# A bidirectional encoder layer: the mLSTM's piece of a step moved between the PV matmuls and the second scores

## Chip, cores and metric

One Trainium2 chip, 8 cores; each core computes one of the eight batch elements with the same program. The metric is the device time in microseconds of the slowest core.

## The reference

One layer on x of 8 x 4096 x 1024, with a conditioning vector that gives shifts, scales and gates:

```python
h = modulate(rms_norm(x, norm_mix_g[l]), sh1, sc1)
proj = h @ w_in[l]
q_a, k_a, v_a, qk_m, v_m, o_m, gates = jnp.split(proj, splits, axis=-1)
y_attn = axial_gqa_attention(q_a, k_a, v_a, ...)      # 8 heads of 64, 2 kv heads, full softmax over 4096
y_mem = bidirectional_mlstm(qk_m, v_m, o_m, gates, ...)  # 4 heads of 128, forward and backward
mix = jnp.concatenate([y_attn, y_mem], axis=-1) @ w_out[l]
x = x + g1[:, None, :] * mix
h = modulate(rms_norm(x, norm_ffn_g[l]), sh2, sc2)
x = x + g2[:, None, :] * ((jax.nn.silu(h @ w_gate[l]) * (h @ w_up[l])) @ w_down[l])
return rms_norm(x, final_norm_g)
```

Attention takes exp(q k / 8) over all keys, multiplies by v and divides by the row sum. The mLSTM is a linear recurrence in chunks, once forward and once backward over the sequence.

## The kernel before

The program has no scheduler at run time: each of the five engines gets its list of instructions, in an order that is written out in Python, and semaphores hold them together. There are three stages: the input projection (to about 490 us), attention together with the mLSTM (to about 1500 us), and the output projection with the FFN.

The change touches only the list of TensorE (PE) in the second stage. Its function is `pe_stage2`. A block of scores g (0 to 1023) belongs to a tile of 128 keys and to 512 queries of two heads. `scores(g)` (line 909) is two matmuls of 64 rows, one for each head, each 512 columns wide, into the two banks of slot g % 2. There are only two slots, so `scores(g)` first waits for exp(g-2) (`act_exp` at g - 1). ScalarE (ACT) takes the exponential of both banks in one instruction of 128 x 1024 (line 1066) into one of six PT buffers. `weigh(g)` (line 928) is eight matmuls of 65 columns that multiply PT with V and the ones behind it; two weighs make the sixteen PV matmuls of a step. A step T issues scores 2T+3, weigh 2T, weigh 2T+1, scores 2T+4, and from step 3 on a piece of other work. There are 512 steps.

Which piece a step has, `fill_at(T)` says. With t = T - 4, up to t = 480, three steps form a group: "both" (item I = t // 3), "none", "third" (item I). Behind that every step is a "third".

- "both" I: the second half of item I-1 (lines 973 to 978, up to four matmuls of 129 columns: the output of a chunk) and the first half of item I (951, 953, 955: chunk scores, forward state, backward state). The backward state runs one head ahead of the output, so items 0 to 31 have line 955 alone, items 32 to 127 all (seven matmuls), items 128 to 159 all but 955.
- "third" I: what the table `third` holds for I, if anything: eight transposes of K for the backward (line 996, kt_b, 16 of them) or forward state (line 1002, kt_f, 16), eight transposes of the finished output (line 1007, yt, 16), four transposes of the attention's output (line 894, turn_o, 31), eight matmuls of 512 columns for a row of the conditioning (line 118, ada_row, 8), or four small fp32 ones (line 124, ada_col, 8). 95 in all, of which 92 lie at or before step 484.

Since item I's "third" comes one step before item I+1's "both", a both has the third's work before it wherever the table holds an entry for I. Counted over the table, of the full boths (32 to 127) 30 have none before them, 18 have a turn_o; of the shorter ones 20 have none and 6 a turn_o; of items 0 to 31, 5 follow a turn_o. 47 thirds up to step 484 are kt_b, kt_f or yt. 17 of the boths from 32 on that have nothing or a turn_o before them begin a group of eight chunks (I % 8 == 0) and have up to five wait instructions in a row ahead of line 951 (transposed K, loaded inputs, the buffer's last reader).

Pieces write PSUM banks 5 and 7; VectorE reads them and GpSimd scales the states, for the piece one group (three steps) later. VectorE, GpSimd and the DMA queue of SyncE walk through the same steps with lists of their own (`dve_stage2`, `pool_stage2`, `sp_stage2`). From step 495 on, `first_proj` adds one matmul of the output projection at the end of each step.

Of the kernel before, what the change touches and what calls it, by code (L numbers as in the profile page):

```python
# [22 lines left out]
def build():  # L23
# [38 lines left out]
    with ExitStack() as es:  # L62
# [53 lines left out]
        def pe_ada_row(n, wbuf, bank):  # L116
            for k in range(8):
                mm = pe.matmul(bank[0:1, :], cond[:, k:k + 1], wbuf[:, k, :], start=(k == 0), stop=(k == 7))  # L118
            mm.then_inc(ada_row, 1)

        def pe_ada_col(n, bank):
            pe.wait_ge(ada_mrow, n + 1)
            for q in range(4):
                mm = pe.matmul(bank[:, q:q + 1], mrow[0:1, q * 128:(q + 1) * 128], ones_f[0:1, 0:1], start=True, stop=True)
            mm.then_inc(ada_col, 1)
# [15 lines left out]
        with ExitStack() as pm:  # L141
# [469 lines left out]
            with ExitStack() as p2:  # L611
# [68 lines left out]
                def fill_at(T):  # L680
                    t = T - T0
                    if t < 3 * NI:
                        return ("both", "none", "third")[t % 3], t // 3
                    if t == 3 * NI:
                        return "both", NI
                    return "third", NI + t - 3 * NI - 1

                store_at = {}
                for o in range(31):
                    T = 16 * (o + 1) + 4  # L690
# [26 lines left out]
                def wait_second_read(I):  # L717
                    if I >= 32:
                        pe.wait_ge(dve_raw, min(I, NI - 1) - 31)
                    elif I >= 0:  # L720
                        wait_first_read(I)


                def wait_item_read(I):
                    kind, n = third.get(I, ("", 0))
                    if kind in ("kt_b", "kt_f"):
                        pe.wait_ge(dve_kt, kt_place[(kind, n)] + 1)
                    elif kind == "yt":
                        pe.wait_ge(dve_y4, n + 1)
                    elif kind == "turn_o":  # L730
                        pe.wait_ge(dve_yst, n + 1)
                    elif kind == "ada_row":
                        pe.wait_ge(ada_mrow, n + 1)
                    elif kind == "ada_col":
                        pe.wait_ge(ada_mod, n + 1)
                    else:
                        wait_second_read(I)
# [153 lines left out]
                def turn_o(o, bank):  # L891
                    pe.wait_ge(dve_ytok, o + 1)
                    for qs in range(4):
                        tr = pe.transpose(bank[:, qs * 128:(qs + 1) * 128], ytok[o % 2][:, qs].rearrange("p e d -> p (e d)"), ident[:])
                    tr.then_inc(pe_oT, 1)

                def pe_stage2():

                    def scores(g):
                        qb, pr, kt, sl = g // 128, (g // 32) % 4, g % 32, g % 2  # L900
                        if g >= 2 * NS:
                            return
                        if g % 128 == 0:
                            pe.wait_ge(q_in[qb % 2], 16 * (qb // 2 + 1))
                        if g >= 2:
                            pe.wait_ge(act_exp, g - 1)
                        for e in range(2):
                            hp = e * 64
                            mm = pe.matmul(ps[2 * sl + e][:, :], KT[hp:hp + 64, kt * 128:(kt + 1) * 128], q_t[qb % 2][hp:hp + 64, pr, :], start=True, stop=True)  # L909
                        mm.then_inc(pe_S, 1)  # L910


                    def weigh(g):
                        kt, o = g % 32, g // 32
                        if g == 0:
                            pe.wait_ge(pool_vone, 1)
                            pe.wait_ge(act_fm, 12 * NB)
                            pe.wait_ge(pool_kv, 2 * NT)
                        if g >= 2 * NS - 2:
                            pe.wait_ge(act_exp, g + 1)  # L920
                        for e in range(2):
                            if kt == 0 and o:
                                pe.wait_ge(dve_osb, 2 * o - 1 + e)
                            if g == 0 and e == 1:
                                pe.wait_ge(act_gate, 5)
                                pe.wait_ge(dve_gate, 2)
                            for qs in range(4):
                                mm = pe.matmul(ps[4 + 2 * e][:, qs * 65:(qs + 1) * 65], PT[g % 6][:, e * 512 + qs * 128:e * 512 + (qs + 1) * 128],  # L928
                                               Vaug[:, kt, e, :], start=(kt == 0 and qs == 0), stop=(kt == 31), skip_group_check=True)
                        mm.then_inc(pe_PV, 1)  # L930
# [50 lines left out]
                    def third_step(I):  # L981
                        if I not in third:
                            return
                        kind, n = third[I]
                        FB, FBb = FBs[(I - 1) % 2], FBbs[(I - 1) % 2]
                        if I <= NI:
                            wait_second_read(I - 1)
                        else:
                            wait_item_read(I - 2)
                        if I < 0:  # L990
                            pe.wait_ge(act_gate, 5)
                            pe.wait_ge(dve_gate, 2)
                        if kind == "kt_b":
                            pe.wait_ge(bw_in[n % 3], 32 * (n // 3 + 1))
                            for ci in range(8):
                                tr = pe.transpose(FBb[:, ci * 128:(ci + 1) * 128], Kb[n % 3][:, ci * 128:(ci + 1) * 128], ident[:])
                            tr.then_inc(pe_kt, 1)
                        elif kind == "kt_f":
                            og = n - 4
                            pe.wait_ge(out_in[og % 3], 48 * (og // 3 + 1))  # L1000
                            for ci in range(8):
                                tr = pe.transpose(FBb[:, ci * 128:(ci + 1) * 128], QK[og % 3][:, 1, ci * 128:(ci + 1) * 128], ident[:])
                            tr.then_inc(pe_kt, 1)
                        elif kind == "yt":
                            pe.wait_ge(dve_fin, 10 * n + 10)
                            for ci in range(8):
                                tr = pe.transpose(FBb[:, ci * 128:(ci + 1) * 128], hn[:, ci, :], ident[:])
                            tr.then_inc(pe_yt, 1)
                        elif kind == "turn_o":
                            turn_o(n, FBb)  # L1010
                        elif kind == "ada_row":
                            pe.wait_ge(wa2_in, 64 * (n - 3))
                            pe_ada_row(n, wa2, FB)
                        else:
                            pe_ada_col(n, FB)


                    def first_proj(m):
                        hf_, k = m // 8, m % 8
                        if m == 0:  # L1020
                            pe.wait_ge(wo_in, 64)
                            pe.wait_ge(mb_in, 16)
                            pe.wait_ge(dve_y4, 16)
                        if m == 8:
                            pe.wait_ge(dve_yst, 31)
                        mm = pe.matmul(ps[7 - 2 * hf_][:, :], mb[:, k, 0:128], wo[:, k, hf_ * 512:(hf_ + 1) * 512], start=(k == 0), stop=(k == 7))
                        if k == 7:
                            mm.then_inc(pe_o, 1)
# [14 lines left out]
                    for T in range(NS):  # L1043
                        scores(2 * T + 3)
                        weigh(2 * T)
                        weigh(2 * T + 1)
                        scores(2 * T + 4)
                        if T >= T0 - 1:
                            kind, I = fill_at(T)
                            if kind == "both":  # L1050
                                if I:
                                    second_step(I - 1)
                                if I < NI:
                                    first_step(I)
                            elif kind == "third":
                                third_step(I)
                        if FP <= T < FP + 16:
                            first_proj(T - FP)

# [589 lines left out]
```

## Time and profile before

| | us |
|---|---|
| median of 3 runs | 2550.7 |
| lowest and highest run | 2550.2, 2859.67 |
| the profiled execution | 2561.04 |
| its span on its slowest core (5) | 2559.4 |
| span of the fastest core (2) | 2534.6 |
| mean granted clock of core 5 | 0.976 |

The profile is one execution, read on its slowest core. Times in the rows are from the start of the span. A row of the timeline joins the same instructions in a run; its second figure is from the first start to the last end, and a bracket gives the idle time of the engine before it and what ended it. The start of a matmul is exact, its end is modelled, and matmuls overlap.

### The profile page before, as it was taken

What the parts mean: (1) busy time and instruction counts of PE and PEld (TensorE: products, weight loads), DVE (VectorE), ACT (ScalarE), POOL (GpSimd) and SP (SyncE); (2) the same over time, 40 slices, a digit from 0 to 9 for tenths busy, and PEclk for the clock granted to TensorE, in tenths of its full rate; (3) what the DMA queues carried; (4) which work ended last, traced back from release to release, by engine and by line L of the source; (5) the groups of instructions that cost most, each with busy time, mean ns of one, the idle gap of its engine ahead of it and who ended that gap; (6) DMA issues with size and microseconds to landing.
All of it is one profiled execution on the core that took longest, in us unless ns stands there. A gap on an engine that the chain in (4) does not pass through costs nothing.

```text
span 2559.4 us, 53353 instructions; the slowest of 8 cores (2534.6 to 2559.4 us)
## 1 busy us (share of the span) xinstructions
PE 2286.6 (89%) x19094; PEld 1186.5 (46%) x19094; DVE 1052.4 (41%) x1988; ACT 1359.6 (53%) x1739; POOL 446.8 (17%) x724
## 2 busy tenths in 40 slices
PE   3899999877788888887888789999999999999996
PEld 1444444444455555454555444444444444444442
DVE  1765665211245555555544332424242414251522
ACT  0345544699899899998999951212121212121210
POOL 1333332101133332232221200101010101010100
PEclk8999999999999999999999999999999999999998
DMA  9633331502454453453321164343535352525251
GB/s 168 150 80 83 95 97 42 124 18 51 65 98 85 78 89 76 58 81 83 76 51 39 41 153 147 107 148 112 152 108 156 104 160 100 164 96 168 90 141 41
DMA packets 135343, 254.32 MB, mean 99 GB/s; under 512 B 17520, under 2 KB 53616, under 8 KB 133872
## 3 DMA queue, kind: packets, MB, share of 16 engines
q1 hardware_dynamic: 116096, 196.24, 27.6%
q0 software_dynamic: 18992, 54.67, 12.1%
q8 instruction: 161, 2.64, 0.4%
q14 instruction: 94, 0.77, 0.1%
HBM read 242.55 MB, written 57.71 MB: 117 GB/s over the span
## 4 chain that ended last, share of the span: by engine, by line
PE 58%; ACT 29%; issue 7%; DVE 2%; DMA 2%; ACTq 1%; another core or an unknown queue 0%; POOL 0%; SPq 0%; DVEq 0%; POOLq 0%
ACT s_PT L1066 27%; PE psall L1424 12%; PE psall L1430 12%; PE psall L1397 12%; PE psall L367 5%; PE psall L1376 4%; PE psall L385 2%; PE psall L909 2%; PE psall L398 2%; PE psall L374 2%; PE psall L928 1%; DMA s_xt<-x 1%; PE psall L403 1%; PE psall L118 1%; ACTq L1065 1%
## 5 line engine op out<-in xcount | busy, mean ns | idle before, releaser
L1066 ACT ACTIVATE s_PT<-psall 128x1024 bf16<-128x1024 f32 x1024 | 947.0, 1092 | 54.2 <-PE psall L909 46.9
L909 PE MATMUL psall<-s_q_t,s_KT 64*128 64x512 bf16 x2048 | 408.2, 392 | 155.5 <-ACT s_PT L1066 143.7
L928 PE MATMUL psall<-s_Vaug,s_PT 128*128 128x65 bf16 x8192 | 348.7, 196 | 15.3 <-issue 14.2
L1476 ACT ACTIVATE s_sg<-psall 128x512 f32<-128x512 f32 x176 | 104.9, 596 | 469.8 <-PE psall L1424 469.8
L928 PEld LDWEIGHTS psall<-s_Vaug,s_PT 128*128 128x128 bf16 x8192 | 285.6, 99 | 132.0 <-issue 131.8
L1424 PE MATMUL psall<-s_KT,s_wgt 128*128 128x512 bf16 x1408 | 334.3, 380 | 2.6 <-ACT s_KT L1463 2.6
L1430 PE MATMUL psall<-s_KT,s_wut 128*128 128x512 bf16 x1408 | 333.9, 380 | 0.0
L1397 PE MATMUL psall<-s_wdT,s_hid 128*128 128x512 bf16 x1408 | 309.8, 379 | 0.9 <-DVE s_hid L1544 0.9
L1544 DVE TENSOR_TENSOR s_hid<-s_sg,psall 128x512 bf16<-128x512 f32 x176 | 120.9, 687 | 456.7 <-PE psall L1430 456.7
L909 PEld LDWEIGHTS psall<-s_q_t,s_KT 64*128 64x128 bf16 x2048 | 111.2, 93 | 292.8 <-issue 254.0
L1424 PEld LDWEIGHTS psall<-s_KT,s_wgt 128*128 128x128 bf16 x1408 | 138.0, 98 | 169.6 <-issue 4.5
L1430 PEld LDWEIGHTS psall<-s_KT,s_wut 128*128 128x128 bf16 x1408 | 138.1, 98 | 167.4 <-issue 2.2
L1397 PEld LDWEIGHTS psall<-s_wdT,s_hid 128*128 128x128 bf16 x1408 | 137.4, 98 | 165.7 <-issue 1.4
L852 POOL TENSOR_SCALAR s_Cf<-s_Pf,s_EG 128x129 bf16<-128x129 f32 x124 | 89.2, 719 | 527.3 <-DVE s_Pf L1133 473.4
L367 PE MATMUL psall<-s_hT,s_win 128*128 128x512 bf16 x768 | 171.9, 380 | 3.7 <-ACT s_so_st L505 3.7
L1150 DVE COPY s_Hraw<-psall 128x258 f32<-128x258 f32 x128 | 54.5, 426 | 191.8 <-PE psall L978 176.3
L1331 POOL TENSOR_SCALAR s_ss<-s_ss 128x1 f32<-128x1 f32 x32 | 6.2, 195 | 676.5 <-ACT s_junk L1456 676.5
L367 PEld LDWEIGHTS psall<-s_hT,s_win 128*128 128x128 bf16 x768 | 74.8, 98 | 93.4 <-issue 8.5
L1376 PE MATMUL psall<-s_wo,s_mb 128*128 128x512 bf16 x496 | 111.9, 379 | 1.6 <-DVE s_Osb L1090 1.6
L1456 ACT ACTIVATE s_junk<-s_x 128x1024 bf16<-128x1024 f32 x32 | 33.9, 1058 | 142.0 <-DVE s_x L1494 142.0
L1143 DVE SCALAR_TENSOR_TENSOR s_Pb<-s_Pb,s_EG,psall 128x129 f32<-128x129 f32 x120 | 41.6, 346 | 93.8 <-PE psall L955 93.8
L385 PE MATMUL psall<-s_raw,s_Dg 128*128 128x512 bf16 x320 | 74.7, 378 | 5.1 <-DVE s_v_st L553 3.9
(176 smaller groups left out, 2405.1 us busy)
## 6 DMA issues: line engine op xcount, KB each, us to landing
s_wgt<-wg_s SPq DMA_DIRECT2D x176, 256.0 KB, 3.0
s_wut<-wu_s SPq DMA_DIRECT2D x176, 256.0 KB, 2.9
s_xt<-x SPq DMA_DIRECT2D x62, 512.0 KB, 6.9
s_xt<-w_ada POOLq DMA_DIRECT2D x32, 256.0 KB, 6.5
s_QK<-qk_s SPq DMA_DIRECT2D x32, 256.0 KB, 7.0
s_mb<-mix_s SPq DMA_DIRECT2D x8, 1024.0 KB, 5.4
out<-s_Osb POOLq DMA_DIRECT2D x16, 512.0 KB, 3.0
out<-s_x2b POOLq DMA_DIRECT2D x16, 512.0 KB, 3.0
```

Source lines behind the costliest of these rows:

```text
L367: mm = pe.matmul(ps[4 + n % 2][:, :], win[:, k, FMC + f * 128:FMC + (f + 1) * 128], hT[tb % 2][:, k, :], start=(k == 0), stop=(k == 7))
L385: mm = pe.matmul(ps[6 + m % 2][:, :], Dg[:, f, k5, :], raw[b % 2][:, f, k5:k5 + 512], start=(k5 == 0), stop=(k5 == 4))
L852: pool.tensor_scalar(Cf[:, (i + 1) % 4, :], Pf[i % 2][:], EG[:, 0, i, j:j + 1], 0.0, op0=ALU.mult, op1=ALU.add).then_inc(pool_cf, 1)
L909: mm = pe.matmul(ps[2 * sl + e][:, :], KT[hp:hp + 64, kt * 128:(kt + 1) * 128], q_t[qb % 2][hp:hp + 64, pr, :], start=True, stop=True)
L928: mm = pe.matmul(ps[4 + 2 * e][:, qs * 65:(qs + 1) * 65], PT[g % 6][:, e * 512 + qs * 128:e * 512 + (qs + 1) * 128], Vaug[:, kt, e, :], st ...
L1066: act.activation(out=PT[g % 6][:], in_=psall[:, sl * 1024:(sl + 1) * 1024], func=AF.Exp, scale=0.125).then_inc(act_exp, 1)
L1376: mm = pe.matmul(ps[bank][:, :], mb[:, k, ti * 128:(ti + 1) * 128], wo[:, k, hf_ * 512:(hf_ + 1) * 512], start=(k == 0), stop=(k == 7))
L1397: mm = pe.matmul(ps[4 + hf_][:, :], hid[:, j, ti * 128:(ti + 1) * 128], wdT[:, j, hf_ * 512:(hf_ + 1) * 512], start=(j == 0), stop=(j == N ...
L1424: mm = pe.matmul(bg[:, :], wgt[n % 4][:, k * 128:(k + 1) * 128], h2T[:, k, :], start=(k == 0), stop=(k == 7))
L1430: mm = pe.matmul(bu[:, :], wut[n % 4][:, k * 128:(k + 1) * 128], h2T[:, k, :], start=(k == 0), stop=(k == 7))
L1476: act.activation(out=sg[n % 2][:], in_=ps[2 * (j % 2)][:, :], func=AF.Silu).then_inc(act_sg, 1)
L1544: dve.tensor_tensor(out=hid[:, j, :], in0=sg[n % 2][:], in1=ps[2 * (j % 2) + 1][:, :], op=ALU.mult).then_inc(dve_hid, 1)
```

## The change

In each step of `pe_stage2` the call `scores(2 * T + 4)` moves from before the piece to behind it. A step so issues scores 2T+3, the sixteen PV matmuls, the piece, scores 2T+4 (and, from step 495, the matmul of `first_proj` last, as before). Nothing else is changed: the instructions, their waits and the lists of the other engines stay.

```diff
                         scores(2 * T + 3)
                         weigh(2 * T)
                         weigh(2 * T + 1)
-                        scores(2 * T + 4)
                         if T >= T0 - 1:
                             kind, I = fill_at(T)
                             if kind == "both":
...
                                     first_step(I)
                             elif kind == "third":
                                 third_step(I)
+                        scores(2 * T + 4)
                         if FP <= T < FP + 16:
                             first_proj(T - FP)
```

## Rows read from the trace of the kernel before

**Rows 1.** The page's first part: busy time of each engine over the span
```profile
PE 2286.6 (89%) x19094; PEld 1186.5 (46%) x19094; DVE 1052.4 (41%) x1988; ACT 1359.6 (53%) x1739; POOL 446.8 (17%) x724
```
**Rows 2.** Busy time by stretches: PE, PEld, DVE, ACT, POOL, clock, DMA share, GB/s
```profile
600.00:700.00 100.00, 76.76 (x1077) 44.59 (x1073) 17.99 (x42) 91.79 (x101) 12.46 (x29) 0.97 0.38 65
...
1000.00:1100.00 100.00, 80.88 (x1153) 49.16 (x1154) 50.55 (x123) 91.30 (x100) 28.55 (x43) 0.93 0.52 66
1200.00:1300.00 100.00, 84.54 (x1273) 51.67 (x1271) 53.27 (x126) 99.89 (x110) 30.05 (x43) 1.00 0.31 64
490.00:1500.00 1010.00, 830.24 (x11804) 497.94 (x11805) 431.36 (x1025) 949.05 (x1030) 243.91 (x385) 0.97 0.38 72
```
**Rows 3.** The source view of the exponentials, line 1066, from 498 to 1500 us
```profile
L1066 ACT ACTIVATE s_PT<-psall x1017: 1018/1112/1140, 497.8 to 1491.0; 128x1024 bf16<-128x1024 f32 x170
...
  PE psall L909: 46.6, 46
...
  PE psall L909: 143.1, 309
```
**Rows 4.** The timeline of ACT: a train of exponentials
```profile
900.73 7.54 ACT L1066 ACTIVATE s_PT<-psall 128x1024 bf16<-128x1024 f32 x8
```
**Rows 5.** The timeline of PE around an ada row
```profile
640.78 0.39 PE L909 MATMUL psall<-s_q_t,s_KT 64*128 64x512 bf16 x2
641.10 1.89 PE L118 MATMUL psall<-s_xt,s_cond 128*1 128x512 bf16 x8
642.92 0.39 PE L909 MATMUL psall<-s_q_t,s_KT 64*128 64x512 bf16 x2
```
**Rows 6.** The timeline of ACT behind the ada row and the ada column
```profile
643.46 5.61 ACT L1066 ACTIVATE s_PT<-psall 128x1024 bf16<-128x1024 f32 x6 [1.00 <-PE psall L909]
649.23 4.69 ACT L1066 ACTIVATE s_PT<-psall 128x1024 bf16<-128x1024 f32 x5 [0.16 <-PE psall L909]
```
**Rows 7.** The timeline of PE around an ada column
```profile
647.39 0.39 PE L909 MATMUL psall<-s_q_t,s_KT 64*128 64x512 bf16 x2
647.71 1.05 PE L124 MATMUL psall<-s_ones_f,s_mrow 1*128 1x1 f32 x8
648.69 0.39 PE L909 MATMUL psall<-s_q_t,s_KT 64*128 64x512 bf16 x2
```
**Rows 8.** The timeline of PE: a step with a full both
```profile
902.00 0.39 PE L909 MATMUL psall<-s_q_t,s_KT 64*128 64x512 bf16 x2 [0.52 <-ACT s_PT L1066]
902.33 0.67 PE L928 MATMUL psall<-s_Vaug,s_PT 128*128 128x65 bf16 x16
902.92 0.39 PE L909 MATMUL psall<-s_q_t,s_KT 64*128 64x512 bf16 x2
903.25 0.23 PE L973 MATMUL psall<-s_Vo,s_Sm 128*128 128x129 bf16 x1
...
903.60 0.22 PE L955 MATMUL psall<-s_Vb,s_Ktb 128*128 128x129 bf16 x1
903.84 0.39 PE L909 MATMUL psall<-s_q_t,s_KT 64*128 64x512 bf16 x2
```
**Rows 9.** PV matmuls by line, 500 to 1500 us
```profile
L928 PE MATMUL psall<-s_Vaug,s_PT 128*128 128x65 bf16 x8128 | 345.3, 196 | 15.3 <-issue 14.2 <-DVE s_Osb L1090 0.7 <-ACT s_PT L1066 0.4
```
**Rows 10.** The timeline of PE: a both that begins a group of eight
```profile
880.31 0.22 PE L951 MATMUL psall<-s_QK 128*128 128x128 bf16 x1 [0.18 <-issue]
...
880.42 0.22 PE L955 MATMUL psall<-s_Vb,s_Ktb 128*128 128x129 bf16 x1
880.57 0.39 PE L909 MATMUL psall<-s_q_t,s_KT 64*128 64x512 bf16 x2
```
**Rows 11.** The timeline of PE: eight transposes
```profile
906.91 0.62 PE L996 MATMUL psall<-s_ident,s_Kb 128*128 128x128 bf16 x8
```
**Rows 12.** Behind a halt of PE: PE's and ACT's timeline
```profile
863.63 0.21 PE L928 MATMUL psall<-s_Vaug,s_PT 128*128 128x65 bf16 x1 [4.75 <-issue]
864.55 1.94 ACT L1066 ACTIVATE s_PT<-psall 128x1024 bf16<-128x1024 f32 x2 [4.94 <-PE psall L909]
```
**Rows 13.** Busy time in a stretch at the lower clock, columns as in rows 2
```profile
917.00:919.50 2.50, 2.50 (x29) 1.75 (x27) 1.17 (x2) 1.78 (x2) 0.00 (x0) 0.51 0.03 7
```

## The prediction

> **What bounds the kernel now.** I first looked at the page's busy shares. TensorE (PE) looks like the fullest engine, at 89% [rows 1], but the share is an average over stages. The change only touches the attention stage, from about 490 to 1500 us, so the next view is the table by stretches of 100 us [rows 2]. There the reader is to compare the ACT column with the PE column: between 1200 and 1300 us ScalarE (ACT) is busy for 99.89 of 100 us and PE for 84.54. Between 1000 and 1100, where the granted clock is 0.93 (a mean of its two levels, 2.4 and 1.2 GHz), ACT too drops to 91.30. So ACT bounds this stage wherever nothing disturbs it, and the rest is time in which ACT waited. The source view of its exponentials [rows 3] gives the size: 46.6 us of waiting for the scores of L909, in only 46 places. In the other direction PE waited 143.1 us in 309 places for an exponential, which costs nothing by itself. The timeline of ACT [rows 4] gives the price of one exponential in a full train: eight in 7.54 us, the last of them 1.14 us long, so (7.54 - 1.14)/7 = 0.915 us from one to the next, and 1024 x 0.915 = 937 us, against some 1001 us that the stage takes.
>
> So the question is not how much work PE has, but how late a pair of scores may come before ACT runs dry.
>
> **The slack of a pair of scores.** The PSUM banks of scores g are free when exp(g-2) has ended, and exp(g) cannot start before scores g are there. Two readings agree on the slack.
> First, duration: in a train an exponential takes up to 1140 ns, the shortest takes 1018 [rows 3]. In the train an exponential starts early and its end is held back by the one before it; that is 1.14 - 1.02 = 0.12 us of spare time.
> Second, the two pieces that are too long already. After the eight matmuls L118 of an ada row, the scores start at 642.92 where the pattern (640.78 + 0.915 = 641.70) wanted them: 1.22 late [rows 5]. ACT was idle 1.00 before the exponential at 643.46 [rows 6]; with the shorter 1.02 that follows, one end lies 2.02 after the other, 1.10 more than 0.915. After the ada column, scores at 648.69 stand against 647.39 + 0.915 = 648.31, 0.38 late [rows 7]; ACT was idle 0.16 [rows 6], so 0.16 + 1.02 - 0.915 = 0.27 lost. 1.22 - 1.10 and 0.38 - 0.27 are 0.12 and 0.11. A pair of scores may come 0.12 us late for nothing; each further microsecond is lost whole, because ACT never catches up.
>
> **How a step fits today.** [rows 8] show a step with the full piece: scores 2T+3 at 902.00, sixteen PV matmuls at 902.33, scores 2T+4 at 902.92, the piece from 903.25 (its seventh matmul at 903.60), the next step's scores at 903.84. The first two scores lie 0.92 apart, exactly one exponential: PE has no spare time between them, and the only wait of PE, 0.52 us in a step without a piece (the bracket at 902.00), stands behind the second scores. The piece lives in that 0.52. The change moves it into the part of the step that has no room.
>
> **The price of a piece, p.** In the new order the second scores come later by: last PV to first matmul of the piece, about 0.03 (the spacing of the PV matmuls, (0.67 - 0.20)/15, 0.20 being the mean of one, [rows 9]), plus the piece's own length between first and last start, plus last matmul to scores, 0.15 (880.42 to 880.57, [rows 10]), less the 0.12 that lie today between the last PV (902.33 + 0.67 - 0.20 = 902.80) and the scores (902.92). That is length + 0.06. A piece then costs p - 0.12.
> - Full "both" (items 32 to 127, seven matmuls): 0.35 + 0.06 = 0.41, loss 0.29.
> - "both" of items 128 to 159 (no backward state, six): 0.35, loss 0.23.
> - "both" of items 0 to 31 (one matmul): 0.06, nothing; the slack hides it.
> - Eight transposes (kt_b, kt_f, yt): 0.62 - 0.22 = 0.40 from first to last start [rows 11], p 0.46, loss 0.34.
> - Four transposes (turn_o): p about 0.24, loss 0.12.
> - ada row: 1.89 - 0.38 + 0.31 (last start 642.61 to scores 642.92) + 0.03 - 0.12 = 1.73, loss 1.61; today 1.10, so 0.51 more.
> - ada column: 1.05 - 0.25 + 0.18 + 0.03 - 0.12 = 0.89, loss 0.77; today 0.27, so 0.50 more.
>
> **Neighbours share a loss.** A lost stretch delays all later exponentials, but the first scores of the next step wait for exp(2T+3), which is not late. PE so runs ahead in the next step by what was lost, and a piece there costs only what it exceeds the one before. Since "both" follows "third" directly, such a pair costs the larger p less 0.12.
>
> **The sum.** Counting the planner's table up to step 484: 30 full boths with no third before them, 30 x 0.29 = 8.7; 20 six-matmul boths alone, x 0.23 = 4.6; turn_o, 18 before full boths x 0.29, 6 before the shorter x 0.23, 5 before items under 32 x 0.12, together 7.2; 47 kt and yt x 0.34 = 16.0; ada, 8 x 0.51 + 8 x 0.50 = 8.1. That is 44.6.
>
> Waits inside a piece now stand ahead of scores. In every eighth both PE stops between the second half and L951 (0.18 "issue", [rows 10]) for waits that are long satisfied: five wait instructions in a row. 17 boths x 0.25 is at most 4.2. At best they vanish, if they are passed while the sixteen PV matmuls still run. I take 2, nearer the middle since neither end has a row in the new place. No other engine's list is changed and no DMA is moved: SP and POOL keep their order, DVE and POOL get the piece's semaphores 0.32 us earlier. Behind the piece's waits stand now the second scores, and for these waits ACT.
>
> Against it: where PE is behind already, order costs nothing. That is after the halts of several microseconds in which PE had nothing to run (4.75 us at 863.63, ACT idle 4.94, [rows 12]) and in the stretches at 1.2 GHz, granted clock 0.51 at 917 to 919.5 [rows 13]. From the stage's mean clock of 0.97 these last some 61 us ((1 - 0.97) x 2 x 1010, [rows 2]). That is 6% of the stage, and with the halts about 9%: -4. And a change between the 64-row scores and 128-row matmuls costs about 0.1 (scores to next matmul 0.32, of which 0.21 is streaming by the spacing 1.51/7 of the L118 matmuls); the new order has two such changes less per piece, worth 0.2 us where PE is the bound, another -2.
> Sum: 44.6 + 2 - 4 - 2 = +41 us. The profiled execution took 2561.0 (span 2559.4), so 2602; the median of the runs is 2550.7, ten lower, and the disturbances that make this difference are not touched: 2550.7 + 41 = 2592. That is +1.6%, and about 2% is what a measurement of this kernel can tell from no change.
>
> The Trainium skill, "TensorEngine Tiling (Array Packing)", Key Properties, says that a change of tiling mode drains TensorE. The 0.1 us between scores and other matmuls agree with it. By that rule the new order saves two drains in a step with a piece and should be the quicker one (a rival, below).
>
> **Rivals.**
> *Nothing is lost (12%).* If the piece runs in the shadow of the PV matmuls, or the second scores are not the late ones. For it: 0.12 slack is a small number from two readings. Against: both places where scores were late lost all but that. Time 2551 to 2570.
> *Fewer mode changes win (4%).* If PE were the true bound in steps with a piece, each would save two changes of 0.1: 255 steps x 0.2 = 51 us, 2500. For it: PE has no gap from 902.00 to 903.84 [rows 8]. Against: ACT is at 99.89 of 100 us. It decides from the point at which ACT waits for PE in an ordinary piece step. By the Trainium skill's rule on mode changes (same page and section) that would be the result; the trace agrees that such a change costs 0.1 us, but does not show it on ACT's path.
> *Waits come out in the open (18%).* The piece starts 0.32 earlier after its step's start, while results of DVE and POOL that it needs may not. Today 0.52 us of room swallow such lateness, afterwards none. If a third of the 160 boths and the thirds pay 0.3 more: about 85 x 0.3 = 25, so 2592 + 25 = 2617.
> *The clock falls more often (4%).* The longer period leaves PE emptier; at the lower clock ACT is idle for 2.50 - 1.78 = 0.72 of 2.50 us [rows 13], so eight more such stretches of 7 us cost 8 x 7 x 0.29 = 16, giving 2608. Against: between 600 and 700 us PE is emptier still (76.76 of 100 us) at 0.97 [rows 2].
>
> **How the numbers follow.** The forecast has 62%, own range 2575 to 2608. The range for 8 in 10 cuts the lower half of "nothing" and the far ends: 2563 to 2618. Over 2% slower begins at 2602: the last two rivals and a tenth of the forecast, 0.28. Faster by 2%: 0.03. Within: 0.69.
>
> **What would show it.** Right: the second scores of a full both start 1.3 us after the first instead of 0.92; ACT shows some 0.2 us of idle (the loss less the 0.10 by which the next exponential's 1.02 exceeds 0.915) before even exponentials in about 140 places, its wait for L909 rises by some 25 to 35 us while its span in the stage rises by 41; in steps without a piece nothing changes; items under 32 cost nothing; ada rows lose 1.6. The clock column and the stages before 490 and after 1530 stay. Wrong: ACT idle unchanged; or a piece's price other than length + 0.06; or a second loss in the both behind a third.

## The result and the profile after

The changed kernel takes 2601.8 us in the median of 5 runs (2594.9 at the lowest), against 2556.5 for the kernel before over its 5 runs. The ratio is 1.0188, 95% interval 1.0154 to 1.0222, so it is slower by 1.5 to 2.2%. The ratio is taken without the runs in which the cores of one die show a lower granted clock and the time is longer (2720.94 us here, 2859.67 for the kernel before). The profiled execution took 2601.79 us, 40.75 more than that of before. Throughout, "lost" means: the end of an exponential comes later behind the end of the one before it than the 0.915 us of a full train.

First the page's row of the exponentials, after (busy, mean ns of one, idle before them and its releaser).

```profile
L1066 ACT ACTIVATE s_PT<-psall 128x1024 bf16<-128x1024 f32 x1024 | 962.0, 1041 | 79.4 <-PE psall L909 69.3
```

Then the source view of line 1066 in the longer stage, after, which answers to [rows 3], and the stage as one stretch, after, which answers to the last line of [rows 2] (PE, PEld, DVE, ACT, POOL, clock, DMA share, GB/s).

```profile
L1066 ACT ACTIVATE s_PT<-psall x1018: 1017/1030/1139, 498.2 to 1532.1; 128x1024 bf16<-128x1024 f32 x170
...
  PE psall L909: 69.3, 106
```

```profile
490.00:1540.00 1050.00, 811.17 (x11802) 487.49 (x11803) 430.21 (x1024) 964.95 (x1033) 243.87 (x385) 0.98 0.36 69
```

The reader is to see three things. The last exponential of the view starts at 1532.1 instead of 1491.0: the whole 41 us lie in this stage. Only about half of the loss shows as idle time with a releaser (69.3 less 46.6, 23 us, in 106 places instead of 46); another 16 us are in ACT's busy column (964.95 against 949.05). An exponential behind a gap counts 1.02 us and not 0.915, which makes some 6 us in 60 more places, and a loss of up to 0.105 us leaves no gap at all. The clock column has not fallen (0.98).

The median exponential lasts 1030 ns instead of 1112. This looks like spare time used up, but it is not: behind every gap the durations start at 1.02 us and grow by about 0.013 with each exponential (1.018, 1.030, 1.042, 1.055, 1.067 in this execution), until they stand at 1.14. There are more gaps now, so fewer exponentials have come that far. The transposes of the attention's output show that the slack is there all the same, PE first and then ACT (each exponential asked for by itself), after.

```profile
965.42 0.39 PE L909 MATMUL psall<-s_q_t,s_KT 64*128 64x512 bf16 x2 [0.52 <-ACT s_PT L1066]
...
966.57 0.39 PE L909 MATMUL psall<-s_q_t,s_KT 64*128 64x512 bf16 x2
```

```profile
966.04 1.07 ACT L1066 ACTIVATE s_PT<-psall 128x1024 bf16<-128x1024 f32 x1
967.11 1.02 ACT L1066 ACTIVATE s_PT<-psall 128x1024 bf16<-128x1024 f32 x1
```

The second scores come 1.15 us after the first, 0.23 late. The exponential before them lasts 1.07 us, which would leave 0.05 of spare time. Yet only (967.11 + 1.02) - (966.04 + 1.07) - 0.915 = 0.11 are lost, so 0.12 were free. Over all eight cores a K transpose costs 0.34 whether the exponential before it lasts 1.02 or 1.07.

Now a step with the full piece, after: PE's timeline, to be laid beside [rows 8].

```profile
713.74 0.39 PE L909 MATMUL psall<-s_q_t,s_KT 64*128 64x512 bf16 x2 [0.52 <-ACT s_PT L1066]
714.06 0.66 PE L928 MATMUL psall<-s_Vaug,s_PT 128*128 128x65 bf16 x16
714.56 0.22 PE L973 MATMUL psall<-s_Vo,s_Sm 128*128 128x129 bf16 x1
...
714.90 0.22 PE L955 MATMUL psall<-s_Vb,s_Ktb 128*128 128x129 bf16 x1
715.05 0.91 PE L909 MATMUL psall<-s_q_t,s_KT 64*128 64x512 bf16 x4
...
716.77 0.39 PE L909 MATMUL psall<-s_q_t,s_KT 64*128 64x512 bf16 x2 [0.21 <-ACT s_PT L1066]
```

And ACT in the same stretch, after.

```profile
715.60 1.94 ACT L1066 ACTIVATE s_PT<-psall 128x1024 bf16<-128x1024 f32 x2 [0.18 <-PE psall L909]
```

The second scores start at 715.05, 1.31 us after the first instead of 0.92. The exponential behind them starts at 715.60 after an idle 0.18; by the arithmetic of the ada rows, 0.18 + 1.02 - 0.915 = 0.285 us are lost. The prediction had 0.29.

A third and the both behind it, after, PE first and then ACT.

```profile
718.51 0.61 PE L996 MATMUL psall<-s_ident,s_Kb 128*128 128x128 bf16 x8
719.06 0.85 PE L909 MATMUL psall<-s_q_t,s_KT 64*128 64x512 bf16 x4
...
720.97 0.39 PE L909 MATMUL psall<-s_q_t,s_KT 64*128 64x512 bf16 x2
```

```profile
719.60 4.76 ACT L1066 ACTIVATE s_PT<-psall 128x1024 bf16<-128x1024 f32 x5 [0.23 <-PE psall L909]
```

The third costs 0.23 + 1.02 - 0.915 = 0.335 us (0.34 in the prediction). The both behind it leaves no gap: five exponentials run from 719.60 past the scores of 720.97. That is the shared loss. It is not quite free, though. A train of five takes 4 x 0.915 + 1.02 = 4.68 us and this one took 4.76, so 0.08 are lost; over the eight cores the median of the full boths behind a K transpose is 0.05.

Behind the transposes of a finished output a both costs more. PE, after:

```profile
781.32 0.22 PE L978 MATMUL psall<-s_Cb,s_QK 128*128 128x129 bf16 x1
781.54 0.22 PE L951 MATMUL psall<-s_QK 128*128 128x128 bf16 x1
...
781.82 0.39 PE L909 MATMUL psall<-s_q_t,s_KT 64*128 64x512 bf16 x2
```

L951 starts 0.22 after L978, where 0.06 is usual: it waits 0.16 for VectorE, whose reading of the output (L1177) ends at 781.39. Here 0.11 are lost; the median of the 11 full boths behind a finished output is 0.17.

Last an ada row, PE and ACT, after, and ACT behind an ada column.

```profile
741.54 0.67 PE L928 MATMUL psall<-s_Vaug,s_PT 128*128 128x65 bf16 x16
742.14 1.89 PE L118 MATMUL psall<-s_xt,s_cond 128*1 128x512 bf16 x8
743.96 0.61 PE L909 MATMUL psall<-s_q_t,s_KT 64*128 64x512 bf16 x4
```

```profile
744.51 5.61 ACT L1066 ACTIVATE s_PT<-psall 128x1024 bf16<-128x1024 f32 x6 [1.60 <-PE psall L909]
750.87 1.94 ACT L1066 ACTIVATE s_PT<-psall 128x1024 bf16<-128x1024 f32 x2 [0.76 <-PE psall L909]
```

They lose 1.60 + 0.105 = 1.71 and 0.76 + 0.105 = 0.87 us, 0.10 more each than predicted.

### The profile page after: what moved, and what is told of

It reads as the page before. It is cut to its first block, busy times and chain, and to the rows that moved or that the text cites. A ratio compares the mean times of both kernels' runs of the same rounds, so it can differ in the third digit from the quotient of the medians.

```text
span 2600.2 us, 53353 instructions; the slowest of 8 cores (2575.0 to 2600.2 us)
## 1 busy us (share of the span) xinstructions
PE 2270.4 (87%) x19094; PEld 1176.6 (45%) x19094; DVE 1052.4 (40%) x1988; ACT 1374.8 (53%) x1739; POOL 446.8 (17%) x724
## 4 chain that ended last, share of the span: by engine, by line
PE 64%; ACT 22%; issue 8%; DVE 2%; DMA 2%; ACTq 1%; POOL 0%; another core or an unknown queue 0%; SPq 0%; DVEq 0%; POOLq 0%
ACT s_PT L1066 21%; PE psall L1424 12%; PE psall L1430 12%; PE psall L1397 12%; PE psall L367 5%; PE psall L909 4%; PE psall L928 4%; PE psall L1376 4%; PE psall L385 2%; PE psall L398 2%; PE psall L374 2%; DMA s_xt<-x 1%; PE psall L403 1%; PE psall L118 1%; PE psall L339 1%
## 5 line engine op out<-in xcount | busy, mean ns | idle before, releaser
L1066 ACT ACTIVATE s_PT<-psall 128x1024 bf16<-128x1024 f32 x1024 | 962.0, 1041 | 79.4 <-PE psall L909 69.3
L909 PE MATMUL psall<-s_q_t,s_KT 64*128 64x512 bf16 x2048 | 401.8, 388 | 219.1 <-ACT s_PT L1066 200.0
L858 POOL TENSOR_SCALAR s_Cb<-s_Pb,s_EG 128x129 bf16<-128x129 f32 x124 | 47.7, 384 | 180.4 <-DVE s_Pb L1143 151.9
```

Source lines behind the costliest of these rows:

```text
L1066: act.activation(out=PT[g % 6][:], in_=psall[:, sl * 1024:(sl + 1) * 1024], func=AF.Exp, scale=0.125).then_inc(act_exp, 1)
```

## The experiments

The theory: between the first and the second scores of a step there is room for the sixteen PV matmuls and 0.12 us more; what exceeds it is lost whole, and a loss gives the next step the same amount of room. Rivals: shares that add up, mode changes of PE, waits that come out, the place behind PV itself.

**Only the thirds ahead of the second scores.** The both of the kernel before stays where it was.

```diff
-                        scores(2 * T + 4)
-                        if T >= T0 - 1:
+                        kind, I = fill_at(T) if T >= T0 - 1 else ("none", 0)
+                        if kind == "third":
+                            third_step(I)
+                        scores(2 * T + 4)
+                        if kind == "both":
...
```

> Only the 'third' pieces stand ahead of the second scores; 'both' pieces stand behind them as in the kernel before. Theory (a pair of scores may come 0.12 us late, the rest is lost whole): kt and yt 47 x 0.34 = 16, turn_o 29 x 0.11 = 3, ada row 8 x 0.60 and ada column 8 x 0.59 = 9.5 by the losses seen after the change; 29, less some 2 for disturbed stretches: +27 us, the boths at zero. Rival (each kind of piece simply has its share of the whole +45): thirds are 95 of 255 pieces, +17, so that this one and the next add up to the whole.

Measured: 2582.6 us, ratio 1.0099 (1.0069 to 1.0129), +25 us. The theory's +27 is met; the additive +17 lies just outside the interval, whose lower end is +18.

**Only the boths ahead.**

```diff
+                        kind, I = fill_at(T) if T >= T0 - 1 else ("none", 0)
+                        if kind == "both":
...
                         scores(2 * T + 4)
+                        if kind == "third":
+                            third_step(I)
```

> Only the 'both' pieces stand ahead of the second scores; 'third' pieces stand behind them. Theory: each full both 0.29 (96), each shorter 0.23 (32), together 35, since none is now covered by a third's loss. On top of it the waits for VectorE's reading of the third's result come out, because the distance from third to both is 0.32 us shorter and its start is not moved: about 0.52 behind 32 kt pieces and 0.67 behind 15 yt pieces, some 25. Together 60, less 5 for disturbed stretches: +55 us. Rival without the waits: +35. Rival with additive shares: +28. By the theory the two parts alone sum to some 82, almost double the whole change.

Measured: 2615.9 us, ratio 1.0232 (1.0198 to 1.0266), +59 us (51 to 68). The theory's +55 is met, the rivals' +35 and +28 are not. This half of the change is slower than all of it, and the halves sum to 84 us where the whole costs 48 by its ratio. PE's timeline of this kernel shows the waits, and a both without one.

```profile
768.20 0.62 PE L1002 MATMUL psall<-s_ident,s_QK 128*128 128x128 bf16 x8
...
769.79 0.22 PE L978 MATMUL psall<-s_Cb,s_QK 128*128 128x129 bf16 x1
770.37 0.22 PE L951 MATMUL psall<-s_QK 128*128 128x128 bf16 x1 [0.36 <-DVE s_Ktf L1169]
...
776.09 0.22 PE L978 MATMUL psall<-s_Cb,s_QK 128*128 128x129 bf16 x1
776.73 0.22 PE L951 MATMUL psall<-s_QK 128*128 128x128 bf16 x1 [0.42 <-DVE s_y L1176]
...
782.47 0.22 PE L978 MATMUL psall<-s_Cb,s_QK 128*128 128x129 bf16 x1
782.58 0.22 PE L951 MATMUL psall<-s_QK 128*128 128x128 bf16 x1
```

Usually L951 starts 0.06 after L978. Behind a K transpose it starts 0.58 after it, behind a finished output 0.64: 0.52 and 0.58 of waiting for VectorE (expected 0.52 and 0.67). In the change both pieces move together, and their distance stays that of the kernel before; so these waits stay as short as they were (0.09 behind a K transpose and 0.22 behind a finished output in the median of either kernel). The last pair is a both without such a wait, at the head of a group of eight: 0.11, only 0.05 for its five wait instructions.

**The whole piece ahead of the PV matmuls.**

```diff
                         scores(2 * T + 3)
+                        if T >= T0 - 1:
...
                         weigh(2 * T)
                         weigh(2 * T + 1)
                         scores(2 * T + 4)
```

> The whole piece stands ahead of the sixteen PV matmuls, directly behind the first scores; the second scores come last, as in the changed kernel. Theory: what counts is only how much work stands between first and second scores, so the same +41 to +46 us as the change, losses of 0.29 and 0.34 per piece. Rival (the place behind the PV matmuls matters, by mode changes or by waits that come out 0.5 us earlier): 10 us or more off, to either side.

These timed runs gave no ratio; the profiled execution's spans were 2576.3 to 2609.6 us. So the kernel ran again.

> The kernel of e3_ahead_of_pv once more, since its timed runs gave no ratio. Its profile showed the same losses per piece as the changed kernel (0.33, 0.11, 1.70, 0.86), so theory: ratio 1.016 to 1.019. Rival (the place before the PV matmuls differs): outside of 1.012 to 1.023.

Measured: ratio 1.0174 (1.0140 to 1.0208), beside 1.0188 of the change. ACT's timeline has the same two prices, 0.18 behind a full both and 0.23 behind a K transpose.

```profile
712.91 3.77 ACT L1066 ACTIVATE s_PT<-psall 128x1024 bf16<-128x1024 f32 x4 [0.18 <-PE psall L909]
716.91 3.82 ACT L1066 ACTIVATE s_PT<-psall 128x1024 bf16<-128x1024 f32 x4 [0.23 <-PE psall L909]
```

So it is not the place behind PV that matters, only that the piece stands ahead of the second scores.

**Only the second half of the boths ahead.**

```diff
+                        kind, I = fill_at(T) if T >= T0 - 1 else ("none", 0)
+                        if kind == "both" and I:
+                            second_step(I - 1)
                         scores(2 * T + 4)
+                        if kind == "both" and I < NI:
+                            first_step(I)
...
```

> Of each both only its second half (up to four matmuls, lines 973 to 978) stands ahead of the second scores; the first half and all thirds stand behind them. Theory: length 0.17 + 0.06 - 0.12 = 0.11 us for each of 128 boths, 14, less 1: +13 us. Rival (each piece that is put there pays at least its two changes of mode, 0.2): +26. Rival (a piece that short hides as items 0 to 31 do): 0.

Measured: ratio 1.0052 (1.0023 to 1.0080), +13 us, as the theory had it. PE's timeline of this kernel:

```profile
779.93 0.67 PE L928 MATMUL psall<-s_Vaug,s_PT 128*128 128x65 bf16 x16
780.43 0.23 PE L973 MATMUL psall<-s_Vo,s_Sm 128*128 128x129 bf16 x1
...
780.61 0.22 PE L978 MATMUL psall<-s_Cb,s_QK 128*128 128x129 bf16 x1
780.76 0.39 PE L909 MATMUL psall<-s_q_t,s_KT 64*128 64x512 bf16 x2
781.15 0.22 PE L951 MATMUL psall<-s_QK 128*128 128x128 bf16 x1
```

The second scores start 0.83 after the PV matmuls instead of 0.59 (902.33 to 902.92 in [rows 8]), so p is 0.24 and the price 0.12 times 128. This kernel has more mode changes than the one before, and pays for none of them: there is room behind its second scores. The interval, 6 to 20 us, leaves out the rival of +26 and that of 0.

**Half an ada row in two places**, in the order of the kernel before.

```diff
+                    def ada_first_half(I):
...
+                        for k in range(4):
+                            pe.matmul(FB[0:1, :], cond[:, k:k + 1], wa2[:, k, :], start=(k == 0), stop=False)
...
+                            elif kind == "none":
+                                ada_first_half(I)
```

> The order of the kernel before; an ada row's eight matmuls are split, four behind the second scores of the 'none' step and four behind those of the 'third' step. Theory (behind the second scores there is room of about 0.6 us, what exceeds it is lost whole): the row loses 1.107 today; with four matmuls less, 1.107 - 4 x 0.2155 = 0.245, twice, so 0.49; 8 x 0.617 = 5 us gained, -5 us. Rival (the ada loss is not the length but its start, a wait for the loaded weights or a change of mode): 0, or slower by a second such loss, +2.

Measured: ratio 1.0001 (0.9969 to 1.0033). The time cannot tell; ACT's timeline can.

```profile
729.46 1.95 ACT L1078 ACTIVATE s_PT<-psall 128x1024 bf16<-128x1024 f32 x2 [0.25 <-PE psall L909]
731.65 2.86 ACT L1078 ACTIVATE s_PT<-psall 128x1024 bf16<-128x1024 f32 x3 [0.25 <-PE psall L909]
```

Each half loses 0.25 + 0.105 = 0.355, not 0.245. The expectation gave each its own 0.12 of slack. But the slack is one budget for a run of late pairs: the full both before the first half, and the first half before the second, had used it. In this stretch the scores start 0.145 us after the exponential that frees their banks as long as PE is in time, 0.32 after it behind the full both (727 us), where the first 0.12 of lateness cost nothing, and 0.62 after it behind each half row. The gain is 8 x (1.107 - 0.71) = 3 us, within the interval, as the rival's 0 is.

**The conditioning as columns**, in the order of the kernel before: weights stationary, the vector moving, two blocks of 128 outputs in each of the two ada steps. GpSimd's reload of the weights waits for the second step, and so does SyncE's fetch of x at step 350; VectorE adds the bias straight to the columns (both not shown in the cut).

```diff
+                    def ada_columns(bank, q0):
+                        for q in (q0, q0 + 1):
+                            for k in range(8):
+                                mm = pe.matmul(bank[:, q:q + 1], wa2[:, k, q * 128:(q + 1) * 128], cond[:, k:k + 1], start=(k == 0), stop=(k == 7))
+                        return mm
...
-                            pe_ada_row(n, wa2, FB)
+                            ada_columns(FB, 0).then_inc(ada_row, 1)
...
-                            pe_ada_col(n, FB)
+                            ada_columns(FB, 2).then_inc(ada_col, 1)
...
-                            pool.wait_ge(ada_row, n)
+                            pool.wait_ge(ada_col, n)
```

> The order of the kernel before; the conditioning is computed as columns (weights stationary, the vector moving with one column): 16 small matmuls in each of the two ada steps, no fp32 transposing matmuls, and GpSimd's reload of the weights waits for the second step instead of the first. Theory: at a spacing of 0.03 to 0.06 us, like the PV matmuls or the transposes, 16 take 0.45 to 0.9; room 0.62 without counting the 0.1 of a mode change: loss 0 to 0.35 in place of 1.107 and 0.27, 8 x 1.38 = 11 us gained at the short end, 5 at the long one: -8 us. Rival (one-column matmuls are bound by the weight loads at 0.1 us each): 1.6 us per step, loss 1 each, +5.

Measured: 2529.6 us, ratio 0.9914 (0.9890 to 0.9938). PE and ACT in such a step:

```profile
727.40 0.39 PE L909 MATMUL psall<-s_q_t,s_KT 64*128 64x512 bf16 x2
727.72 0.55 PE L984 MATMUL psall<-s_cond,s_xt 128*128 128x1 bf16 x16
728.31 0.39 PE L909 MATMUL psall<-s_q_t,s_KT 64*128 64x512 bf16 x2
```

```profile
723.21 11.37 ACT L1072 ACTIVATE s_PT<-psall 128x1024 bf16<-128x1024 f32 x12
```

Sixteen one-column matmuls fit behind the second scores (0.91 from scores to scores), and ACT's train runs through: both ada losses are gone, 11 us. The kernel gained 22. Two runs were for the rest.

> The kernel of e6_ada_columns once more. It measured 0.9914 where the losses that it removes, 8 x (1.107 + 0.270) = 11.0 us, give 0.9957. Theory (the rest was chance, since the halts of PE in its profile were fewer by some 10 us than before): 0.993 to 0.998. Rival (a real second gain): 0.989 to 0.993.

Again 0.9924 (0.9895 to 0.9953). The figure lies in the rival's range, the interval reaches into the theory's.

> The changed order with the conditioning computed as columns. Theory: a set of 16 one-column matmuls took 0.39 us from first to last start in e6_ada_columns and 0.20 more to the scores, so p = 0.03 + 0.39 + 0.20 - 0.13 = 0.49 and a loss of 0.37 in each of 16 steps, 6, in place of 8 x (1.71 + 0.86) = 20.6 in the changed kernel: 14.6 less, so +30 us against the kernel before (ratio 1.012). Rival (e6_ada_columns gained some 10 us more than the two losses account for, by something of its own): +20 (1.008).

The columns in the changed order: 1.0068 (1.0038 to 1.0097), +17 us, the rival's side again, though the theory's 1.012 is not far outside. So the columns bring some 8 to 13 us that the two losses do not explain. Where part of them lies, a table of stretches shows: 840 to 880 us, the slowest core of the kernel before, then of the kernel with columns.

```profile
840.00:880.00 40.00, 31.35 (x449) 19.11 (x446) 17.19 (x39) 34.32 (x37) 12.08 (x18) 0.91 0.60 104
```

```profile
840.00:880.00 40.00, 34.82 (x543) 21.56 (x540) 23.17 (x57) 39.87 (x45) 12.84 (x22) 1.00 0.53 96
```

In the kernel before PE halts here for some microseconds with nothing to run [rows 12], on all eight cores: their ACT is busy for 30.86 to 34.32 of 40 us. With columns it is 39.81 to 39.87 on all eight. One cause could be tried.

```diff
-                            pool.wait_ge(ada_row, n)
+                            pool.wait_ge(ada_col, n)
```

> The kernel before with one edit: GpSimd's reload of the ada weights waits for the ada column (ada_col) instead of the row (ada_row), three steps later, as in the kernels with columns. Theory of the second gain there (8 to 11 us above what the two losses account for): the reload's transfers then no longer meet the fetch of PE's instructions, whose halts cost ACT some 20 us: 0.993 to 0.997. Rival (the halts depend on where PE's program is cut into fetched blocks, which only another list of instructions moves): 0.998 to 1.002.

Its timed runs gave no ratio, but its profile decides: on its slowest core the halt is still there.

```profile
840.00:880.00 40.00, 30.61 (x422) 17.98 (x418) 18.26 (x44) 32.34 (x36) 9.37 (x15) 0.91 0.48 90
```

On its eight cores ACT is busy for 32.34 to 35.81 us, so the later reload does not remove the halt. Nor is the halt tied to the row form: it stands in the changed kernel too (ACT busy for 30.26 to 35.95 us), but in the kernel with only the boths ahead, whose reload is that of before, the longest distance between two exponentials there is 2.1 to 2.5 us on all eight cores, against 5.4 to 9.3 in the kernel before. So in these profiles, one of each kernel, the halt changes with the order of PE's instructions alone. Why one order has it and another not was not shown and stays open.

The stretch is also not the whole of the second gain. Taken over the stage in the mean of the eight cores, the distances over 3 us cost 20.2 us in the kernel before and 10.6 and 15.8 in the two profiles with columns; the smaller losses outside the ada steps fell from some 20 to some 16 us in both.

## Why the prediction was right, and where not

- *What bounds the stage.* Right: ACT's train. PE became emptier (811 of 1050 us against 830 of 1010) and the kernel slower.
- *The slack of 0.12 and "the rest is lost whole".* Right for pieces of 0.24, 0.41, 0.46 and 1.8 us; items under 32 lost nothing, as a rule. Medians over the eight cores: full both 0.29, six-matmul both 0.23, K transpose and finished output 0.34, turn_o 0.11. Half an ada row showed its limit: it is one budget for neighbours that come late in a row, not one for each. Of the two readings behind it the second, from the ada losses, carries it. The first, that a duration over 1.02 is spare time, holds only for a train that has run long enough to reach 1.14.
- *p = length + 0.06.* Right for all 128-row pieces: the full both took 1.31 from scores to scores, 0.39 more than the 0.92 of before, where 0.41 was reckoned. Missed for the ada pieces: the prediction took 0.03 from the last PV to the first matmul for all, but L118 starts 0.13 after the last PV (741.54 + 0.67 - 0.20 = 742.01, then 742.14). So an ada row costs 0.60 and an ada column 0.60 more than before, not 0.51 and 0.50: 1.5 us in the sum.
- *Neighbours share a loss.* Right in the main. The two halves alone cost 25 and 59 us, the whole 48; of the 36 between them some 25 are the waits of the second half, the rest is sharing. But the both behind a third was put at nothing and costs 0.05 behind a K transpose and 0.17 behind a finished output, some 3.5 us in all: a small second loss, which the prediction named as a sign of being wrong.
- *Waits inside a piece.* Taken at 2 us, for 17 boths that begin a group of eight. (The count takes in item 160, which has no first half; it is 16.) There the 0.25 of today shrinks to about 0.05, so near 1. The waits that came out were others, those for VectorE behind the 15 finished outputs: 0.22 in the median, as in the kernel before, but there they lay behind the second scores and cost next to nothing (0.02 at a full both). Here they cost some 2.5 us. So the rival "waits come out" is real as a mechanism and small in this change; it came in full when only the boths were moved.
- *Fewer mode changes win.* The Trainium skill ("TensorEngine Tiling (Array Packing)", Key Properties) has each change of mode drain PE. The rows show about 0.1 us for one. But ACT's path did not hold it: fewer changes did not win in the change, more of them did not lose with the second half alone.
- *The clock.* Not lower, as said.
- *What would show it.* 140 places with idle were expected, 106 came (46 before). The view names only gaps over 0.15 us, and the six-matmul boths, whose 0.23 leaves 0.125 of idle, stay under that. Losses near 0.11, as of turn_o, leave no idle time, only a longer distance between two ends, and the prediction's own formula says so.
- *The time.* +41 in the profile, as summed; the ratio makes it +48 (39 to 57), and 2592 was 10 under the median. The fit of the profile is in part luck. By the medians of the eight cores, each times its count, the prices add up to 49 us, not to 44.6 + 2: what is over comes from the ada pieces and the second losses behind thirds. The losses in single steps (distances up to 3 us) in fact grew by 43.1 in the mean of the eight cores, from 31.8 to 74.9, so the sum's -6 for disturbed stretches was about right, though its two parts are not isolated. The missing 2.6 was made up by the halts over 3 us, which cost 20.2 us in the mean before and 17.8 after. That is chance as far as the runs show, since such halts cost from 15.6 to 31.2 us on the cores of one execution before, and from 8.8 to 26.1 after.

## What to carry to other kernels

Where one engine's train bounds a stage and another feeds it through two buffers, ask of each feeding how late it may come, not how busy the feeder is: filler belongs behind the feeding that has room behind it. The slack is read where a feeding did come too late, as its lateness less what the bounding engine lost by it; the durations of that engine agree with it only in a long unbroken train, and short ones do not mean that the slack is gone. Price two moved pieces together, since a loss at one is room at the next, and moving only one of a dependent pair can cost more than moving both, where one waits for what another engine makes of the other.

The version that beat both kernels keeps the order of before and cuts down the pieces that exceed their room: 0.9914 and 0.9924 with the conditioning as columns.

## What had not been expected

Sixteen matmuls that each load 128 columns of weights and move a single column take 0.026 us each ((0.55 - 0.16)/15, 0.16 being one's duration), so 1024 x 256 weights pass in 0.4 us; the row form takes 1.89 us for twice that [rows 5]. And a halt of several microseconds that struck all eight cores at one place of the program is short or gone in kernels where PE's instructions differ. The third is the growth of an exponential's duration with its place in the train, 0.013 us from one to the next, while their distance stays 0.915.
